# Moving the first pair's slot weights, four transfers, the expert ranks and GpSimd's affine in a two-layer GLA / mLSTM / mixture-of-experts step

## The chip, the core and the metric

The kernel runs on one core of one Trainium2 chip. The metric is the time of one execution on the device in microseconds (us), lower is better; the median of three runs before the change is 1139.62 us.

## What is computed

The reference is one inference step of a two-layer backbone over 384 tokens of width 1024: 128 context tokens and 256 latent tokens, which share all weights. Layer 0 mixes tokens by gated linear attention (GLA), layer 1 by an mLSTM; each mixer is followed by a normalisation with a scaled residual, and then by a mixture of experts. All is float32.

```
for l in (0, 1):
    h = x * (1 + scale) + shift                       # modulation from c, c_ctx
    x = layernorm(ALPHA * x + gate * mixer_l(h))      # GLA or mLSTM, 4 heads, chunks of 64
    h = x * (1 + scale') + shift'
    glog, elog = h @ w_group, h @ w_expert            # 4 groups of 8 experts
    two experts of the best group per token, weights comb
    y = sum over e of (silu(h @ w_gate[e]) * (h @ w_up[e]) * comb[:, e]) @ w_down[e]
    x = layernorm(ALPHA * x + gate' * y)
```

There are 32 experts per layer, each with 3 MB of weights; every expert's weights are read in each layer, 192 MB in all.

## The kernel before, in words

Five engines run lists of their own and meet by semaphores. The sync engine (SP) issues the weight transfers in pieces of 1 MB ([128 x 2048] float32) into `ring`, which has room for two experts of three pieces each: piece 0 and 1 are the two halves of gate and up weights, piece 2 is the down weights. TensorE (PE) multiplies, VectorE (DVE) and ScalarE (ACT) evacuate and compute, GpSimd (POOL) issues some transfers, does masks, and multiplies the normalised rows by the norm's gain and adds its bias.

**Ahead of the experts.** After the mixer's last head, `out_projection(l)` makes the mixer's output, the norm follows in three tiles of 128 tokens (`joined`, `hat`, `keep_hat` on DVE and ACT), and PE computes the router's logits. DVE picks two experts for each token in a long row of small instructions and signals `assign`. PE's `route(l)` turns `hT` back into rows of tokens tile by tile (L1164; ACT copies each tile out and stores it to `h_store`, L1746), then counts with small matmuls which place every token gets in the list of its expert (`ranks`). DVE builds one-hot rows from the slots (L2290, L2294; ACT does the second choice, L1755 to L1757), PE turns them into token numbers (`gather`, in three groups of 1, 2 and 3 blocks of 128 slots), DVE writes these as integers (`tokens_of`, L2284 to L2285), and POOL fetches the rows by six indirect transfers (L633) once all three tiles are stored (`h_out`). PE turns the fetched blocks (L1206) and ACT copies them into `xg`; when the first four blocks are there (`xg_first`) the experts begin.

**The experts.** They run in 16 pairs, each expert on one half of PE's columns. For each pair: DVE copies the pair's slot columns into `xs` (`bring_x`, L2335, after reading two offsets from memory into registers, L2338); PE does the first halves of gate and up (`up_first`, 16 matmuls at L1229), then the second (`up_second`); ACT applies SiLU (L1775), DVE multiplies (`keep_hidden`, L2370), PE turns (L1238), ACT copies (L1779), PE multiplies by the down weights in two halves (`down`, L1246). DVE makes the pair's slot weights (`pair_weights`, six instructions, L2422 to L2439) and, with ACT (`mix_gates`, L1802) and `mix_context` (L2382), one gate per slot; with it the down products are scaled out of PSUM (`gated`, L2375, signals `ya_sb` and `yb_sb`), split in two parts, and PE adds them back to the token tiles (`add_parts`, L1253). The first pairs are written out, pairs 2 to 14 are a loop. Bank 6 of PSUM holds the up products of one pair and then the first half of its down products, so `up_first` of pair 1 waits for `ya_sb` of pair 0.

For pair 1 three of the four up pieces go not to the ring but to tiles that are idle by then (`early_up`: `zT`, `hT`, `st0`; L545, L548). Overfull experts run as extra blocks at the end (one in layer 0, two in layer 1).

**The end of a layer.** `joined`, `hat` and `keep_hat` of the second norm (L1922, L1931 to L1936, L1950; ACT L1624 to L1636) give `hT` for the next layer. In layer 0, POOL's `affine(1)` (L623, L624) makes the next residual `xT` at the same time. Its two rows `ln_row` come with the gate rows by `bring_rows` (L612). Layer 1 begins with the gate products (L768), then a chain of small rows on DVE and ACT (L2087 to L2128, L1703 to L1715) beside the first head's projections.

DVE's list around pair 0, with L2449 as the last row of the list of extra blocks, is set by these lines:

```
keep_hidden(0)
bring_x(1)
pair_weights(0)
keep_y(0)
cut_y(0)
```

## Time and profile before

| what | us |
|---|---|
| runs: median of 3 (lowest, highest) | 1139.62 (1132.14, 1140.8) |
| the profiled execution, by itself | 1142.95 |
| its span in the trace | 1141.2 |
| PE busy in the span | 1047.4 (92%) |
| DVE busy | 515.7 (45%) |
| DMA bytes, mean rate | 328.08 MB, 287 GB/s |

The trace is of one execution; times in it are microseconds from the start of the span. A row of the timeline gives the start, the duration of the (merged) instructions, engine, line, operation, tiles written and read, the count, and in brackets how long the engine was idle ahead of it and what ended that. `region` is one large tile that many smaller ones share, so that several tiles show under that name. In the windows, PEclk is the granted clock of TensorE as a share of 2.4 GHz.

### The profile page before, as it was taken

The page shows a single profiled execution, that of the slowest core. Times are in us where ns is not written, and L with a number is a line of the kernel's source. Part 1 is how long each engine was busy: PE and PEld are TensorE (multiplying, and loading weights), DVE is VectorE, ACT ScalarE, POOL GpSimd, SP SyncE. Part 2 cuts the span into 40 slices and gives each one's busy share as a digit, 9 for nine tenths or more (in the row PEclk, how much of TensorE's full clock was granted, in tenths as well). Part 3 has the DMA queues.
Part 4 walks back from the last instruction along what each step waited for, and adds up shares of the span by engine and source line. Part 5 has one row for each costly group of instructions (what it writes and reads, how often), then busy time and mean ns, then how long its engine had stood idle before and what let it go on. Part 6 is the DMA issues. An engine that isn't in the chain of part 4 may idle for free.

```text
span 1141.2 us, 13425 instructions
## 1 busy us (share of the span) xinstructions
PE 1047.4 (92%) x4516; PEld 501.1 (44%) x4516; DVE 515.7 (45%) x1188; ACT 317.7 (28%) x546; POOL 97.3 (9%) x169
## 2 busy tenths in 40 slices
PE   6999999999988999999969999999978999999995
PEld 3444534444543333333435656645553433333442
DVE  2374232336553554555674123212765345555455
ACT  1343321222431222222233334341252122221223
POOL 4000000013230000000031000000430000000000
PEclk9999999999899999999989999999969999999998
DMA  9994447493598999999852313213468899999973
GB/s 368 421 398 184 194 194 271 172 412 145 235 359 337 416 419 421 422 422 420 347 223 117 128 58 138 74 37 119 167 256 369 312 420 422 418 418 422 422 306 115
DMA packets 51305, 328.08 MB, mean 287 GB/s; under 512 B 6144, under 2 KB 8784, under 8 KB 14528
## 3 DMA queue, kind: packets, MB, share of 16 engines
q1 hardware_dynamic: 44672, 299.92, 65.3%
q0 software_dynamic: 4832, 20.68, 4.8%
q10 hardware_dynamic: 1760, 6.94, 1.6%
q8 instruction: 24, 0.39, 0.1%
q14 instruction: 17, 0.14, 0.0%
HBM read 320.64 MB, written 6.88 MB: 287 GB/s over the span
## 4 chain that ended last, share of the span: by engine, by line
PE 60%; DMA 28%; DVE 5%; issue 3%; ACT 2%; SPq 2%; POOL 0%; DVEq 0%; ACTq 0%; POOLq 0%
PE bank L768 34%; DMA ring<-in_w_moe 22%; PE bank L1229 13%; DMA ring<-in_w_mod 4%; PE bank L794 3%; PE bank L1246 2%; PE bank L1253 2%; DMA ring<-in_w_out 1%; SPq L514 1%; PE bank L1288 1%; DVE zT L1919 1%; DMA region<-h_store,toki 1%; PE bank L1206 1%; DVE lstat L1922 1%; PE bank L1297 1%
## 5 line engine op out<-in xcount | busy, mean ns | idle before, releaser
L1229 PE MATMUL bank<-ring,region 128*64 128x512 f32 x976 | 225.3, 595 | 25.9 <-DMA ring<-in_w_moe 23.2
L768 PE MATMUL bank<-ring,hT 128*128 128x512 f32 x336 | 148.1, 596 | 0.0
L1229 PEld LDWEIGHTS bank<-ring,region 128*64 128x64 f32 x976 | 73.3, 137 | 147.5 <-issue 146.4
L1246 PE MATMUL bank<-ring,region 128*64 128x512 f32 x512 | 116.5, 598 | 0.9 <-ACT region L1779 0.9
L768 PEld LDWEIGHTS bank<-ring,hT 128*128 128x128 f32 x336 | 63.0, 190 | 77.8 <-issue 76.7
L768 PE MATMUL bank<-ring,region 128*128 128x512 f32 x192 | 85.4, 597 | 4.9 <-ACT region L1737 1.6
L1789 ACT ACTIVATE hi<-region 128x512 fp32r<-128x512 f32 x60 | 37.7, 630 | 169.8 <-DVE region L2375 169.8
L768 PE MATMUL bank<-hT,ring 128*128 128x384 f32 x224 | 77.5, 499 | 1.2 <-DMA ring<-in_w_in 1.2
L2370 DVE TENSOR_TENSOR region<-region,bank 128x256 f32<-128x256 f32 x32 | 13.5, 421 | 139.9 <-ACT region L1775 139.9
L1253 PE MATMUL bank<-hi,onehot 128*128 128x512 f32 x180 | 73.9, 410 | 0.0
L1253 PE MATMUL bank<-lo,onehot 128*128 128x512 f32 x180 | 70.6, 392 | 0.0
L2375 DVE TENSOR_TENSOR region<-bank,region 128x512 f32<-128x512 f32 x60 | 41.3, 691 | 49.8 <-PE bank L1246 49.6
L1246 PEld LDWEIGHTS bank<-ring,region 128*64 128x64 f32 x512 | 34.2, 137 | 66.8 <-issue 65.1
L1802 ACT ACTIVATE region<-region 128x1024 f32<-128x1024 f32 x30 | 34.4, 1148 | 93.3 <-DVE region L2439 93.3
L768 PEld LDWEIGHTS bank<-ring,region 128*128 128x128 f32 x192 | 35.5, 190 | 47.5 <-issue 42.8
L768 PEld LDWEIGHTS bank<-hT,ring 128*128 128x128 f32 x224 | 42.4, 194 | 30.9 <-issue 5.9
L1527 ACT ACTIVATE region<-bank 128x512 f32<-128x512 f32 x24 | 14.3, 596 | 127.0 <-PE bank L768 127.0
L768 PE MATMUL bank<-region 64*128 64x256 f32 (+6 forms) x264 | 47.8, 398 | 0.8 <-DVEq L1885 0.4
L1253 PEld LDWEIGHTS bank<-hi,onehot 128*128 128x128 f32 x180 | 33.8, 188 | 30.8 <-issue 22.7
L2335 DVE COPY region<-region 128x512 f32 x67 | 25.8, 425 | 44.2 <-issue 37.7
L2382 DVE SCALAR_TENSOR_TENSOR region<-region 128x1024 f32<-128x1024 f32 x30 | 38.4, 1280 | 2.4 <-ACT region L1802 2.4
L2198 DVE TENSOR_TENSOR region<-region,bank 128x384 f32<-128x384 f32 x8 | 4.4, 554 | 77.3 <-PE bank L768 77.1
(355 smaller groups left out, 1288.9 us busy)
## 6 DMA issues: line engine op xcount, KB each, us to landing
ring<-in_w_moe SPq DMA_DIRECT2D x195, 1024.0 KB, 8.6
ring<-in_w_mod SPq DMA_DIRECT2D x42, 1024.0 KB, 11.1
ring<-in_w_in SPq DMA_DIRECT2D x21, 1024.0 KB, 8.1
region<-in_w_mod SPq DMA_DIRECT2D x5, 1024.0 KB, 13.8
ring<-in_w_out SPq DMA_DIRECT2D x4, 1024.0 KB, 7.3
ring<-in_w_out SPq DMA_DIRECT2D x8, 512.0 KB, 7.5
region<-gate_store POOLq DMA_DIRECT2D x4, 1024.0 KB, 7.7
region<-in_lnrows POOLq DMA_DIRECT2D x4, 1024.0 KB, 10.6
```

The costliest lines, as they stand in the source:

```text
L768: ins = pe.matmul(out, lhsT, rhs, start=start, stop=stop, skip_group_check=True)
L794: ins = pe.matmul(b[c * P // CT:(c + 1) * P // CT, :], scT[:, k, :], w[:, c, :], start=k == 0, stop=k == KD - 1, skip_group_check=True)
L1229: ins = pe.matmul(bank[6][u * CAP:(u + 1) * CAP, :], xs[:, k, u * CAP:(u + 1) * CAP], places[u][:, at:at + 2 * DE], start=k == 0, stop=k = ...
L1246: ins = pe.matmul(bank[6 + y][u * CAP:(u + 1) * CAP, :], turned[:, f, u * CAP:(u + 1) * CAP], w, start=f == 0, stop=f == FE - 1, skip_grou ...
L1253: return pe.matmul(bank[2 * t + y][:, :], onehot[last][:, t * P:(t + 1) * P], part[last][:, c], start=False, stop=False, skip_group_check= ...
L1527: ins = f(both[:, :, 0:DV], o[:, :].rearrange("p (a c) -> p a c", a=2), ACT.Copy)
L1789: f(hi[0][:, c], ysb[:, 1, c], ACT.Copy).then_inc(S["y_cut"], 1)
L1802: f(mixed[last], gate_row[:, 1, :], ACT.Copy, scale=wsum[last][0]).then_inc(S["gate_mix"], 1)
L2335: return dve.tensor_copy(xs[:, :, u * CAP:(u + 1) * CAP], xg[:, :, bass.ds(off, CAP)])
L2370: dve.tensor_tensor(hid, sg, bank[6][:, DE:2 * DE], ALU.mult).then_inc(S["hid_ready"], 1)
L2375: return dve.tensor_tensor(ysb[:, 1, c], b, mixed[last][:, c], ALU.mult)
L2382: dve.scalar_tensor_tensor(out=mixed[last], in0=gate_row[:, 0, :], scalar=wsum[last][1], in1=mixed[last], op0=ALU.mult, op1=ALU.add).then_ ...
```

## The change

It moves work; what is computed stays.

- DVE makes `pair_weights(0)` ahead of `keep_hidden(0)`; ACT's `mix_gates(0)` goes ahead of its `keep_hidden(0)`. The two offsets of a pair are read (`places_of`) ahead of the product that `bring_x` stands behind, in the loop too.
- SP: of the three early pieces for pair 1, the one into `zT` is issued when the norm is done, the one into `st0` in layer 0 behind the first turned half tile and in layer 1 at once, and only the one into `hT` still waits for the last fetched block. The 1 MB mLSTM state (`st_ml`) is loaded behind the extra blocks of layer 0 and not between pairs 2 and 3.
- POOL: `bring_rows` is cut in two; `ln_row` of the second norms is fetched when the layer's last down pieces have landed. `affine(1)` waits until `hT` is whole.
- PE: the ranks come ahead of the turning of the third tile; the three residual products (`add_input`, L1280) come between the groups of token numbers.
- DVE: `tokens_of(0)` stands ahead of the second group's one-hot rows.

```diff
@@ sync @@
+                def into_states():
+                    sp.wait_ge(S["heads_done"], l + 1)
+                    if l == 0:
+                        sp.wait_ge(S["pj_ready"], PJ_ROUTE + 1)
+                    sp.wait_ge(landed[0][1], 16 * (g0 // G + 1))
+                    sp.dma_start(early_up[2], A["w_moe"][(l * NE + G) * 3 + 1]).then_inc(landed[0][1], 16)
+                def into_features(u):
+                    sp.wait_ge(landed[u][0], 16 * (g0 // G + 1))
+                    sp.dma_start(early_up[u], A["w_moe"][(l * NE + G + u) * 3]).then_inc(landed[u][0], 16)
+                if l == 1:
+                    into_states()
                 sp.wait_ge(S["x_new"], NT * (2 * l + 1))
                 for half in (S["ht_a"], S["ht_d"]):
                     sp.wait_ge(half, NT * (2 * l + 1))
+                into_features(0)
+                if l == 0:
+                    into_states()
                 sp.wait_ge(rows_at[SC - 1], 16 * (l + 1))
...
+                into_features(1)
...
                 bring(2, 1, 1)
-                if l == 0:
-                    sp.dma_start(st0[:, :, :], A["st_ml"]).then_inc(S["state_in"], 16)
...
+                if l == 0:
+                    sp.dma_start(st0[:, :, :], A["st_ml"]).then_inc(S["state_in"], 16)
                 sp.wait_ge(used[2], g0 + NE)
@@ gpsimd @@
+            def bring_affine(x):
+                if x % 2:
+                    for u in range(G):
+                        pool.wait_ge(last_down[u], 16 * (x // 2 + 1))
                 pool.dma_start(ln_row[:, :, :], A["lnrows"][x:x + 1].broadcast_to([P, 2, D])).then_inc(S["rows_in"], 16)
             def affine(x):
                 pool.wait_ge(S["rows_in"], 32 * (x + 1))
+                if x % 2:
+                    pool.wait_ge(S["ht_a"], NT * (x + 1))
+                    pool.wait_ge(S["ht_d"], NT * (x + 1))
@@ tensor @@
+                turn_tokens(0)
+                turn_tokens(1)
                 pe.wait_ge(S["assign"], l + 1)
...
                 ins.then_inc(S["ranks"], 1)
+                turn_tokens(2)
             def gather(l):
-                add_input(l, EARLY_SUMS)
...
+                    if n < 2:
+                        add_input(l, (EARLY_SUMS[0:1], EARLY_SUMS[1:])[n])
@@ scalar @@
                 gate(0)
+                mix_gates(0)
                 keep_hidden(0)
-                mix_gates(0)
@@ vector @@
-                    if n:
-                        tokens_of(n - 1)
+                    if n != 1:
+                        tokens_of(n // 2)
...
+                off = places_of(1)
                 dve.wait_ge(S["list_row"], l + 1)
...
-                dve.wait_ge(S["rows_in"], 32 * (2 * l + 2))
+                dve.wait_ge(S["rows_in"], 32 * (2 * l + 1) + 16)
+                dve.wait_ge(S["xg_ready"], l + 1)
+                pair_weights(0)
                 keep_hidden(0)
-                bring_x(1)
-                pair_weights(0)
+                bring_x(1, off)
                 keep_y(0)
                 cut_y(0)
+                off = places_of(2)
                 keep_hidden(1)
-                bring_x(2)
+                bring_x(2, off)
                 with dve.Fori(2, NPAIR - 1) as i:
+                    off = places_of(i + 1)
                     keep_hidden(i)
-                    bring_x(i + 1)
+                    bring_x(i + 1, off)
```

Line numbers differ between the two versions, since lines were added above. DVE's list around pair 0 of layer 0 reads before (the row with `sg_ready` is `keep_hidden(0)`, the loads from `offi` are the pair's offsets, the last two rows are the first two of `pair_weights(0)`):

```order
L2449 SCALAR_TENSOR_TENSOR colx<-bank,colx 128x11 [waits dve_step]
L2370 TENSOR_TENSOR region<-region,bank 128x256 [waits dve_step,sg_ready,rows_in]
L2338 TENSOR_LOAD offi
L2338 ISA x2
L2338 TENSOR_LOAD offi
L2338 ISA x2
L2335 ISA [waits gu_ready,xg_ready]
L2335 COPY region<-region 128x8x64
L2335 ISA
L2335 COPY region<-region 128x8x64
L2422 COPY pcol<-colq 128x1
L2424 SCALAR_TENSOR_TENSOR region<-region,pcol 128x384 [waits cw_step]
```

and DVE's list at the same place now:

```order
L2483 SCALAR_TENSOR_TENSOR colx<-bank,colx 128x11 [waits dve_step]
L2455 COPY pcol<-colq 128x1 [waits dve_step,xg_ready,rows_in]
L2457 SCALAR_TENSOR_TENSOR region<-region,pcol 128x384 [waits cw_step]
L2459 SCALAR_TENSOR_TENSOR region<-region,pcol 128x384
L2462 TENSOR_TENSOR region<-region 128x384 [waits cw_step]
L2471 TENSOR_REDUCE region<-region 128x1 [waits cw_step]
L2472 TENSOR_REDUCE region<-region 128x1
L2403 TENSOR_TENSOR region<-region,bank 128x256 [waits sg_ready]
L2366 ISA [waits gu_ready,xg_ready]
L2366 COPY region<-region 128x8x64
```

The six rows of the slot weights stand ahead of the product that waits for SiLU, and the two offset loads have gone from between that product and the copies.

PE's list in `route` of layer 0, before (the first two rows turn the third tile, the rows with `mb` are the ranks, the last is the residual products):

```order
L1164 MATMUL bank<-ident,hT 128x128 [waits pj_free]
L1164 MATMUL bank<-ident,hT 128x128 x3
L768 MATMUL bank<-mb,trib 128x32 [waits assign]
L768 MATMUL bank<-mb,onesb 128x32
L768 MATMUL bank<-mb,trib 128x32
L768 MATMUL bank<-mb,onesb 128x32 x2
L768 MATMUL bank<-mb,trib 128x32
L768 MATMUL bank<-mb,onesb 128x32 x3
L1280 MATMUL bank<-xT,alpha_i 128x512 [waits x_new] x3
```

and PE's list there now (L820 is a modulation piece):

```order
L794 MATMUL bank<-mb,trib 128x32 [waits assign]
L794 MATMUL bank<-mb,onesb 128x32
L794 MATMUL bank<-mb,trib 128x32
L794 MATMUL bank<-mb,onesb 128x32 x2
L794 MATMUL bank<-mb,trib 128x32
L794 MATMUL bank<-mb,onesb 128x32 x3
L1191 MATMUL bank<-ident,hT 128x128 [waits pj_free]
L1191 MATMUL bank<-ident,hT 128x128 x3
L1191 MATMUL bank<-ident,hT 128x128 [waits pj_free]
L1191 MATMUL bank<-ident,hT 128x128 x3
L820 MATMUL bank<-region,scT 32x512 [waits late_at]
```

The whole third tile stands behind the ranks, and the residual products are further down.

POOL's list at the end of layer 0, before (the two rows after `acc_done` write ones, then the affine begins):

```order
L737 MEMSET keep 128x3
L740 MEMSET region 128x3 [waits acc_done]
L740 MEMSET region 128x3
L623 TENSOR_TENSOR xT<-zT,region 128x1024 [waits hat_d,hat_a,rows_in]
L624 TENSOR_TENSOR xT<-xT,region 128x1024 [waits pool_step]
```

and POOL's list there now:

```order
L761 MEMSET keep 128x3
L635 DMA region<-in_lnrows 128x2048 [waits last_down1,last_down0]
L765 MEMSET region 128x3 [waits acc_done]
L765 MEMSET region 128x3
L646 TENSOR_TENSOR xT<-zT,region 128x1024 [waits hat_a,ht_d,hat_d,ht_a,rows_in]
```

The fetch of `ln_row` stands there with its wait, and the affine's first instruction waits for both halves of `hT`.

## Rows read from the trace of the kernel before

**Rows 1.** Chain of waits that ended last: start, us, what.

```profile
342.85 3.06 issue
345.92 8.80 PE bank L1229 x32
...
391.19 3.67 PE bank L1229 x16
395.56 10.39 DMA ring<-in_w_moe
406.08 3.67 PE bank L1229 x16
...
561.98 7.02 PE bank L1246 x32
...
584.15 1.31 DVE lstat L1922 x2
...
872.86 2.91 issue
875.77 8.80 PE bank L1229 x32
```

**Rows 2.** Timeline around pair 0 of layer 0: DVE, ACT, PE.

```profile
337.75 0.42 DVE L2370 TENSOR_TENSOR region<-region,bank 128x256 f32<-128x256 f32 x1 [3.11 <-ACT region L1775]
...
339.20 3.65 PE L1246 MATMUL bank<-ring,region 128*64 128x512 f32 x16 [0.47 <-ACT region L1779]
339.20 0.91 DVE L2335 COPY region<-region 128x512 f32 x2 [1.03 <-issue]
...
342.32 0.27 DVE L2439 TENSOR_REDUCE region<-region 128x1 f32<-128x128 f32 x1
342.63 1.15 ACT L1802 ACTIVATE region<-region 128x1024 f32<-128x1024 f32 x1 [3.48 <-DVE region L2439]
...
345.13 1.29 DVE L2375 TENSOR_TENSOR region<-bank,region 128x512 f32<-128x512 f32 x2
```

**Rows 3.** Windows of 2 us: busy PE, PEld, DVE, ACT, POOL, PEclk, DMA share, GB/s.

```profile
348.00:350.00 2.00, 2.00 (x6) 0.61 (x4) 1.90 (x6) 0.00 (x0) 0.00 (x0) 0.50 1.01 299
```

**Rows 4.** Timeline between pairs 1 and 2 of layer 0.

```profile
354.63 1.99 PE L1280 MATMUL bank<-xT,alpha_i 128*128 128x512 f32 x4
...
356.54 0.76 DVE L2335 COPY region<-region 128x512 f32 x2 [0.96 <-issue]
357.65 3.66 PE L1229 MATMUL bank<-ring,region 128*64 128x512 f32 x16 [1.03 <-DVE region L2335]
```

**Rows 5.** Timeline of the second norm of layer 0 and layer 1's first product.

```profile
586.37 0.16 DVE L1932 SCALAR_TENSOR_TENSOR lnb_t<-lmv,lstd 128x1 f32<-128x1 f32 x1
...
588.20 2.34 POOL L623 TENSOR_TENSOR xT<-zT,region 128x1024 f32<-128x1024 f32 x1
...
588.90 1.65 DVE L1932 SCALAR_TENSOR_TENSOR lnb_t<-lmv,lstd 128x1 f32<-128x1 f32 x1
...
593.46 2.10 DVE L1932 SCALAR_TENSOR_TENSOR lnb_t<-lmv,lstd 128x1 f32<-128x1 f32 x1
...
599.31 7.17 PE L768 MATMUL bank<-hT,modrows 128*128 128x384 f32 x16 [0.91 <-ACT hT L1636]
```

**Rows 6.** Timeline of layer 1's first gate rows on DVE and ACT.

```profile
625.95 0.94 DVE L2128 TENSOR_TENSOR region<-region 4x768 f32<-4x768 f32 x1
...
631.18 1.28 ACT L1715 ACT_TABLE_LOAD   x1
```

**Rows 7.** DMA issues, count, KB, us to landing: third tile's store, layer 0 (issued 307.38).

```profile
h_store<-region ACTq DMA_DIRECT2D x1, 512.0 KB, 4.0
```

**Rows 8.** Timeline of the gather: layer 0's first fetch, layer 1's last token numbers.

```profile
312.68 1.09 POOL L633 DMA_INDIRECT region<-h_store,toki  x1 [16.46 <-DVE toki L2285]
...
843.16 0.62 PE L768 MATMUL bank<-tokid,region 128*128 128x1 bf16 x18 [1.42 <-ACT region L1757]
```

**Rows 9.** DMA issues: the slowest fetch of affine rows, in layer 0.

```profile
region<-in_lnrows POOLq DMA_DIRECT2D x1, 1024.0 KB, 14.4
```

More of the change, by code:

```diff
@@ L541, in _ @@
                     sp.wait_ge(half, NT * (2 * l + 1))
+                into_features(0)
+                if l == 0:
+                    into_states()
                 sp.wait_ge(rows_at[SC - 1], 16 * (l + 1))
-                for u in range(G):
-                    sp.wait_ge(landed[u][0], 16 * (g0 // G + 1))
-                    sp.dma_start(early_up[u], A["w_moe"][(l * NE + G + u) * 3]).then_inc(landed[u][0], 16)
-                sp.wait_ge(S["heads_done"], l + 1)
-                sp.wait_ge(landed[0][1], 16 * (g0 // G + 1))
-                sp.dma_start(early_up[2], A["w_moe"][(l * NE + G) * 3 + 1]).then_inc(landed[0][1], 16)
+                into_features(1)
                 for u in range(G):
@@ L742, in _ @@
                 else:
-                    bring_rows(3)
+                    bring_gates(3)
+                    bring_affine(3)
             pool.wait_ge(S["fin_state"], DEPTH * H + 1)
@@ L1158, in route, with turn_tokens @@
             def route(l):
-                for t in range(NT):
+                def turn_tokens(t):
                     for q in range(2):
@@ L2335, in take, with places_of, bring_x @@
                     return dve.tensor_copy(xs[:, :, u * CAP:(u + 1) * CAP], xg[:, :, bass.ds(off, CAP)])
-                def bring_x(i):
-                    off = [dve.value_load(offi[0:1, bass.ds(i * G + u, 1)], min_val=0, max_val=NS) for u in range(G)]
+                def places_of(i):
+                    return [dve.value_load(offi[0:1, bass.ds(i * G + u, 1)], min_val=0, max_val=NS) for u in range(G)]
+                def bring_x(i, off):
                     if isinstance(i, int) and i < 2:
```

13 lines of the change are left out of this document (8 added, 5 removed).

## The prediction

> **What bounds the kernel now.** I read the chain of waits first, because the page's 92% for PE is a mean over stages with different limits. The chain shows two kinds of stage. From the fifth expert pair on, every pair repeats two rows: a wait for a 1 MB weight transfer and 16 up products [rows 1]; from 391.19 to 406.08 that is 14.89 us a pair. PE's own work is shorter: two times 3.66 us of up products, 3.65 of down products [rows 1, 2, 4] and twelve row additions that fit in the 10.39 us of the transfer row beside the second up half. So there the weight stream is the limit, and its end moves only if its start moves, or if bytes leave it. Before that, in pairs 0 to 2, the chain lies on PE itself, and it has a hole: "issue" 3.06 us in layer 0, 2.91 us in layer 1, each followed by 32 up products that take 8.80 us [rows 1], where twice 3.66 is 7.3.
>
> The timeline around pair 0 then shows what the hole is [rows 2]. The down products start at 339.20 and their 16 take 3.65, so PE is done at 342.85. The next up products write bank 6, and DVE takes the first half of the down products out of it only at 345.13. DVE comes so late because it first makes pair 0's slot weights: they begin behind the copies of 339.20 and end at 342.59 (342.32 and 0.27), then ACT's mixing takes 1.15 and DVE's own a little more. Earlier, ahead of the product at 337.75, DVE had stood idle for 3.11 us.
>
> Third I looked at the layer boundary [rows 5]: a tiny DVE instruction (128 x 1) that took 0.16 us at 586.37 takes 1.65 and 2.10 us once GpSimd's affine runs. The first of these ends at 590.55, and GpSimd's instruction ends at 590.54 (588.20 and 2.34).
>
> **The change part by part.** All sums are against the profiled execution, 1142.95 us, which is 3.3 us over the median of the runs; the gain is then taken from the median.
>
> *Slot weights of pair 0.* Six instructions, 2.5 us from 340.1 to 342.59 [rows 2], move into the 3.11 us idle ahead of 337.75. They fit with 0.6 us to spare; the gate row and the list rows that they read must be there, and the wait for these is now ahead of the product. ACT's 1.15 us of mixing then falls while PE turns, and costs its copy about 0.1 us. DVE's own mixing stands behind the copies and ends near 340.4, before the first down half is made, so bank 6 is free near 342 and PE goes on at 342.9. That takes away 3.06 and 2.91 us less some 0.1 each: 5.8 us. The 8.80 us of up products behind the hole are slow because the granted clock there is 0.50, that is 1.2 GHz [rows 3], after PE had stood still; without the hole I take 7.3 us, a gain of 1.5 in each layer, 3.0 us. Bounds of that: nothing, if the clock falls for another reason, and 3.0.
>
> *Offsets read early.* Between pair 1 and 2, PE's additions take 1.99 us from 354.63, but the next up products begin at 357.65, since DVE's copies stand behind 0.96 us of "issue" [rows 4], the two offset loads. With them ahead, the copies end about 1 us sooner and the additions cover the rest: 3.02 becomes 2.05, or 0.95 a layer, 1.9 us. In the loop DVE waits for SiLU anyway and the weight stream is the limit, so there it gives nothing; if that cover were gone it would be 0.96 us a pair.
>
> *What this does to the stream.* All pieces that pair 3 and later ones need are issued when PE gives a place of the ring free, so the stream's steady part starts as much sooner as PE reaches pair 2. I carry the gain of pairs 0 to 2 through to the end of each layer in full: 5.8 + 3.0 + 1.9 = 10.7 us. The bound from below is that transfers take the hole's place (first rival).
>
> *Affine behind the norm.* The two held instructions lose 1.65 + 2.10 - 2 x 0.16 = 3.4 us [rows 5]. ACT's copies of the last tile are next; following the tiles through with 0.16 us in place of both, the first gate product starts 2.9 us sooner than 599.31. Those 16 products take 7.17 us, partly at the lower clock, and a shorter wait can put more of them there: up to 0.7 us. I take 2.5 us, bounds 0 and 3.4. The affine, 6 instructions of 2.34 us and some 15 us in all, now runs beside layer 1's gate rows. Their DVE chain ends at 626.89 (625.95 and 0.94), and ACT turns to it at 631.18 [rows 6], so 4.3 us are free.
>
> *Moved transfers.* The mLSTM state and one affine fetch leave the first pairs, where PE is the limit: no gain by themselves, but they keep the shorter hole free. The affine rows are now asked for when the last down pieces land, before the second half of the 7.02 us of down products at 561.98, and DVE asks for them at 584.15 [rows 1]: some 18 us against 14.4 at worst [rows 9]. Nothing is lost. In layer 1 two extra blocks give more room. The pieces into zT and st0 are there long before pair 1. SP has nothing behind the new waits that is due earlier.
>
> *Ranks, token numbers, gather.* In layer 0 the ranks come about 1 us earlier, and token numbers of block 0 some 2 us earlier. But the first fetch, at 312.68 [rows 8], also needs the third tile's store, issued at 307.38 and landing 4.0 later, at 311.4 [rows 7]. So at most 0.8 us can be won there, and the st0 piece now runs just ahead of that store. The Trainium skill, "DMA: Bandwidth & Descriptors", section "Issuing engines are not separate DMA queues", says that transfers of all engines run on the same 16 DMA engines and interleave; by that the store would land later by up to the time of one piece, and the gather would lose where the earlier token numbers promise a gain. In layer 1 the ranks were not late, and turning the third tile behind them delays ACT by some 2 us; the last token numbers at 843.16 already waited for ACT [rows 8], so the last fetches come about 1 us later, of which the slow turning there hides a part. I take a loss of 0.5 us for both layers together; bounds are a gain of 1.6 and a loss of 4.6 us (a piece of about 2.5 us ahead of the store in layer 0, ACT's 2.1 in layer 1).
>
> Sum: 10.7 + 2.5 - 0.5 = 12.7 us; 1142.95 becomes 1130.3, and from the median of 1139.6 that is 1127.0 us.
>
> **The rivals.**
>
> *A transfer takes the hole's place.* At 348 to 350 the DMA share is 1.01 [rows 3], and it is near that from 322 to 354. If the stream already limits pairs 1 and 2, the 5.8 and 3.0 us stay as waits for weights, and 1.9 + 2.5 - 0.5 = 3.9 us are left: 1135.7. Against it: pair 1's pieces were all there when its products began in the row after the hole, and up to 4 MB (about 10 us of the stream) leave this stretch in layer 0, 3 MB in layer 1.
>
> *The boundary is paid back.* The held rows [rows 5] say that whoever comes second waits for the whole of the other's instruction. The affine then holds rows of layer 1's gate chain in the same way. If more than 4.3 us [rows 6] are lost there, PE's turning of the gate rows comes late and the 2.5 us are gone: 1129.5. The Trainium skill, "SBUF — State Buffer", section "Who interferes with whom", states this as a lock: a VectorE instruction with two inputs in SBUF contends with a GpSimd instruction that reads SBUF, and the one that issues second blocks fully. The trace agrees for the three cases in rows 5; no row shows the gate chain beside the affine.
>
> *More than forecast.* All of the boundary (3.4), and the gather's upper bound (a gain of 1.6): 10.7 + 3.4 + 1.6 = 15.7, or 1124 us.
>
> *Slower: the gather.* One mechanism, in the stretch from the third tile's turning to the first up products: the tile's store stands behind the ranks and behind early pieces, and the six fetches wait for all three stores. If the pieces also share the DMA engines with the fetches, the price is 2.5 for a piece, 2.1 for ACT and some 0.5 for each of six fetches, 7.6 us a layer. From 6.6 us a layer it eats the other gains (13.2); at 7.6 the time is 1141.6. Against it: the zT and st0 pieces are asked for before the fetches begin, and only hT's comes behind them.
>
> *It does not do what it says.* The order shows that the slot weights and the loads did move; but if the hole is not bank 6 (the row says only "issue"), the stall stays and the time is near 1136, as in the first rival.
>
> **How the numbers follow.** Forecast 0.50, with its own range of 1124 to 1130; transfers or another stall in the hole's place 0.20; boundary paid back 0.15; more than forecast 0.11; gather 0.04. The range leaves out the gather and what lies beyond the best case: 1121 to 1135. About 1% (11.4 us, so 1128.2) is what a measurement of this kernel can tell from no change. Faster by over 1% are the upper rival, about 0.8 of the forecast and some of the paid-back boundary (0.11 + 0.40 + 0.07): 0.58. Slower by over 1% would need the gather twice as dear as I can price it: 0.02. The rest, 0.40, lies within 1%.
>
> **What would show it.** Right: in the chain no "issue" ahead of the 32 up products of pair 1 in either layer, and these at 7.3 us; DVE's product behind the six slot-weight rows still within 0.1 us of SiLU; up products of pair 2 some 2.05 us behind pair 1's; the small instructions of the second norm at 0.16 us each, and the affine behind them; the loop still at 14.9 us a pair. Wrong: a wait for a transfer or for another engine in place of the hole, the clock at 0.50 in pair 1 all the same, gate rows of layer 1 late, or the first up products of a layer coming later behind the norm than before by more than 2 us.

## The result, and the profile after

The changed kernel takes 1137.06 us in the median of 20 runs; the kernel before, run as often, takes 1143.46. The ratio is 0.9943, with a 95% interval from 0.9924 to 0.9962: 6.5 us less, and not below 4.3 or above 8.7. The forecast was 12.7 us less and 1127.0 us. So the direction was right, the gain came half as large, and the time lies above the range. A part of that is the base: the three runs that were shown had a median of 1139.62, 3.8 us below that of the twenty.

The profiled execution took 1134.62 us, with a span of 1132.9. Its chain of waits, the pieces that answer to [rows 1, 4] (start, us, what; L1260 are the up products, L1277 the down products, L1311 the residual products, L1328 the extra block's down products, L794 at 591.50 the gate products):

```profile
340.92 3.65 PE bank L1277 x16
344.58 6.87 PE bank L1260 x32
351.44 1.91 PE bank L1311 x4
353.36 3.65 PE bank L1260 x16
...
566.94 8.73 DMA ring<-in_w_moe
575.81 1.95 PE bank L1328 x8
...
591.50 38.90 PE bank L794 x96
...
864.63 3.65 PE bank L1277 x16
868.28 6.87 PE bank L1260 x32
875.15 1.91 PE bank L1311 x4
877.13 3.65 PE bank L1260 x16
```

The hole is gone in both layers: 340.92 and 3.65 end at 344.57, and the 32 up products begin at 344.58. They take 6.87 us where they took 8.80 [rows 1], and the next pair follows 1.91 us behind them where it was 3.02 [rows 4]. New is a transfer in the chain at the end of layer 0, ahead of the extra block's down products.

The timeline around pair 0, beside [rows 2]:

```profile
338.96 0.28 DVE L2472 TENSOR_REDUCE region<-region 128x1 f32<-128x128 f32 x1
...
339.34 1.14 ACT L1833 ACTIVATE region<-region 128x1024 f32<-128x1024 f32 x1
339.47 0.42 DVE L2403 TENSOR_TENSOR region<-region,bank 128x256 f32<-128x256 f32 x1 [0.23 <-ACT region L1806]
339.81 0.76 DVE L2366 COPY region<-region 128x512 f32 x2
...
342.98 0.69 DVE L2408 TENSOR_TENSOR region<-bank,region 128x512 f32<-128x512 f32 x1 [1.18 <-PE bank L1277]
```

The slot weights end at 339.24, ahead of the product; the mixing runs beside the copies; and DVE takes the first down half out of bank 6 at 342.98, before PE needs the bank at 344.57. It now waits for PE and not PE for it. The window behind it, beside [rows 3] (busy PE, PEld, DVE, ACT, POOL, PEclk, DMA share, GB/s):

```profile
345.00:347.00 2.00, 2.00 (x13) 0.59 (x10) 1.97 (x6) 0.63 (x1) 0.00 (x0) 1.00 0.96 299
```

The granted clock is 1.00, the higher level, where it was 0.50.

The layer boundary, beside [rows 5]:

```profile
587.60 0.16 DVE L1963 SCALAR_TENSOR_TENSOR lnb_t<-lmv,lstd 128x1 f32<-128x1 f32 x1
...
591.50 2.34 POOL L646 TENSOR_TENSOR xT<-zT,region 128x1024 f32<-128x1024 f32 x1 [7.66 <-ACT hT L1667]
591.50 7.98 PE L794 MATMUL bank<-hT,modrows 128*128 128x384 f32 x16 [1.79 <-ACT hT L1667]
...
601.51 3.96 POOL L646 TENSOR_TENSOR xT<-zT,region 128x1024 f32<-128x1024 f32 x1 [0.24 <-POOL xT L647]
601.52 1.75 DVE L2118 TENSOR_TENSOR region<-region,tiny 4x1536 f32<-4x1536 f32 x1 [10.39 <-ACT region L1734]
```

All three small rows of the norm take 0.16 us, and the affine starts with the gate products. Where a DVE row of layer 1's gate chain with two inputs in SBUF meets it, at 601.52, it is GpSimd that pays in this trace: 3.96 us for an instruction that takes 2.34. In other traces it is the DVE row (see the affine's wait below).

Then the places where time was lost. In layer 0 the third tile's store, issued at 306.74, beside [rows 7, 8] (DMA issues: engine, count, KB, us to landing):

```profile
h_store<-region ACTq DMA_DIRECT2D x1, 512.0 KB, 6.8
```

and the fetch that stands behind it in the timeline:

```profile
313.85 1.06 POOL L656 DMA_INDIRECT region<-h_store,toki  x1 [16.52 <-DMA h_store<-region]
```

The store needs 6.8 us and not 4.0, and the first fetch now waits for the store, no longer for the token numbers. Layer 1's route in the timeline, beside [rows 8]:

```profile
829.45 0.26 DVE L2297 TENSOR_TENSOR mb<-region 128x96 bf16<-128x96 f32 x1
...
832.01 0.60 ACT L1775 ACTIVATE region<-bank 128x512 f32<-128x512 f32 x1 [0.26 <-PE bank L1191]
...
832.99 1.28 ACT L1779 ACT_TABLE_LOAD   x1 [0.39 <-ACT region L1775]
...
837.18 3.76 PE L1311 MATMUL bank<-xT,alpha_i 128*128 128x512 f32 x4
...
838.30 1.25 ACT L1788 ACTIVATE region<-region,onet 128x1152 bf16<-128x1152 bf16 x1
...
840.73 0.67 PE L794 MATMUL bank<-tokid,region 128*128 128x1 bf16 x18
...
842.14 0.94 POOL L656 DMA_INDIRECT region<-h_store,toki  x1 [1.95 <-DVE toki L2316]
```

ACT copies the third tile out until 832.61, so its table load and its one-hot rows come late; the last token numbers start 11.02 us behind the end of the row that writes `mb` (829.71), where it was 7.27 before, and the fourth fetch waits for them. The extra block of layer 0:

```profile
569.84 1.95 PE L1319 MATMUL bank<-ring,region 128*64 128x256 f32 x16
571.95 1.95 PE L1319 MATMUL bank<-ring,region 128*64 128x256 f32 x16 [0.16 <-DMA ring<-in_w_moe]
...
575.81 1.94 PE L1328 MATMUL bank<-ring,region 128*64 128x512 f32 x8 [0.54 <-DMA ring<-in_w_moe]
```

and the transfers issued there:

```profile
ring<-in_w_moe SPq DMA_DIRECT2D x3, 1024.0 KB, 8.7
st<-in_st_ml SPq DMA_DIRECT2D x1, 1028.0 KB, 10.5
region<-in_lnrows POOLq DMA_DIRECT2D x1, 1024.0 KB, 5.1
```

PE waits twice for the extra block's weights, which it did not before, when the three pieces issued there landed 6.3 us behind their issue.

### The profile page after: what moved, and what is told of

It is laid out like the page before. It is cut to its first block, busy times and chain, and to the rows that moved or that the text cites. A ratio compares the mean times of both kernels' runs of the same rounds, so it can differ in the third digit from the quotient of the medians.

```text
span 1132.9 us, 13417 instructions
## 1 busy us (share of the span) xinstructions
PE 1044.0 (92%) x4516; PEld 497.9 (44%) x4516; DVE 510.0 (45%) x1188; ACT 316.9 (28%) x546; POOL 100.2 (9%) x169
## 4 chain that ended last, share of the span: by engine, by line
PE 57%; DMA 26%; DVE 9%; ACT 4%; issue 2%; SPq 1%; PEld 0%; DVEq 0%; PEldq 0%; ACTq 0%
PE bank L794 34%; DMA ring<-in_w_moe 23%; PE bank L1260 13%; PE bank L1277 2%; PE bank L820 2%; PE bank L1284 1%; DMA ring<-in_w_out 1%; SPq L515 1%; DVE zT L1950 1%; PE bank L1311 1%; DMA ring<-in_w_mod 1%; PE bank L836 1%; DVE lstat L1953 1%; PE bank L1319 1%; DVE region L2078 1%
## 5 line engine op out<-in xcount | busy, mean ns | idle before, releaser
L1260 PE MATMUL bank<-ring,region 128*64 128x512 f32 x976 | 225.4, 596 | 25.1 <-DMA ring<-in_w_moe 23.8
L794 PE MATMUL bank<-ring,hT 128*128 128x512 f32 x336 | 148.1, 596 | 0.0
L1260 PEld LDWEIGHTS bank<-ring,region 128*64 128x64 f32 x976 | 73.7, 137 | 146.9 <-issue 145.1
L1277 PE MATMUL bank<-ring,region 128*64 128x512 f32 x512 | 116.7, 598 | 1.2 <-ACT region L1810 0.9
L794 PEld LDWEIGHTS bank<-ring,hT 128*128 128x128 f32 x336 | 62.9, 190 | 77.8 <-issue 76.8
L794 PE MATMUL bank<-ring,region 128*128 128x512 f32 x192 | 85.4, 597 | 4.8 <-ACT region L1768 1.6
L794 PE MATMUL bank<-hT,ring 128*128 128x384 f32 x224 | 75.8, 490 | 1.6 <-DMA ring<-in_w_in 1.6
L1277 PEld LDWEIGHTS bank<-ring,region 128*64 128x64 f32 x512 | 34.3, 137 | 67.2 <-issue 65.7
L794 PEld LDWEIGHTS bank<-ring,region 128*128 128x128 f32 x192 | 35.5, 190 | 47.4 <-issue 42.8
L794 PEld LDWEIGHTS bank<-hT,ring 128*128 128x128 f32 x224 | 41.6, 190 | 30.5 <-issue 4.7
L1558 ACT ACTIVATE region<-bank 128x512 f32<-128x512 f32 x24 | 14.3, 596 | 126.0 <-PE bank L794 126.0
L794 PE MATMUL bank<-region 64*128 64x256 f32 (+6 forms) x264 | 47.8, 398 | 0.8 <-DVEq L1916 0.4
L2438 DVE TENSOR_TENSOR lo<-region,hi 128x512 fp32r<-128x512 f32 x60 | 38.6, 684 | 0.0
```

Source lines behind the costliest of these rows:

```text
L794: ins = pe.matmul(out, lhsT, rhs, start=start, stop=stop, skip_group_check=True)
L1260: ins = pe.matmul(bank[6][u * CAP:(u + 1) * CAP, :], xs[:, k, u * CAP:(u + 1) * CAP], places[u][:, at:at + 2 * DE], start=k == 0, stop=k = ...
L1277: ins = pe.matmul(bank[6 + y][u * CAP:(u + 1) * CAP, :], turned[:, f, u * CAP:(u + 1) * CAP], w, start=f == 0, stop=f == FE - 1, skip_grou ...
L1558: ins = f(both[:, :, 0:DV], o[:, :].rearrange("p (a c) -> p a c", a=2), ACT.Copy)
L2438: ins = dve.tensor_tensor(lo[0][:, c], ysb[:, 1, c], hi[0][:, c], ALU.subtract)
```

## The experiments

A total is given as a median, and as its ratio to the kernel before, measured beside it, with a 95% interval in brackets. The intervals of all versions that have the new slot weights overlap, so the totals cannot tell these versions apart. Each run also gives one trace, in which the stages can be read apart even where the totals scatter (the kernel before ran between 1132 and 1151 us). Four stages, each as the distance between two rows of the timeline: *pairs 0 to 2*, from the first up products of pair 0 to those of pair 2; *extra block*, from its up to its down products (the first of two in layer 1); *boundary*, from the extra block's down products to layer 1's first gate product; *behind mb*, from the end of DVE's row that writes `mb` to the layer's first up products. Us, layer 0 / layer 1:

| kernel | pairs 0 to 2 | extra block | boundary | behind mb |
|---|---|---|---|---|
| before | 32.40 / 32.32 | 5.41 / 5.41 | 19.15 | 20.26 / 19.37 |
| before, again (e_before2) | 32.34 / 30.62 | 5.41 / 5.41 | 19.16 | 19.33 / 19.03 |
| before with slot weights and offsets (e_slots) | 26.58 / 26.76 | 5.41 / 5.41 | 19.17 | 20.56 / 19.12 |
| before with the affine's wait (e_affine) | 30.69 / 32.33 | 5.41 / 5.41 | 15.71 | 20.59 / 19.48 |
| changed | 26.30 / 26.38 | 5.97 / 5.42 | 15.69 | 22.40 / 21.04 |
| changed, again (e_after2) | 26.31 / 26.38 | 6.16 / 5.78 | 15.70 | 23.30 / 21.06 |
| changed, route's order of before (e_route_back) | 26.30 / 26.38 | 6.03 / 5.62 | 15.70 | 23.56 / 19.14 |
| changed, early pieces of before (e_pieces_back) | 27.07 / 26.91 | 6.89 / 5.96 | 15.72 | 20.41 / 21.55 |
| changed, affine rows later (e_rows_late) | 26.29 / 26.38 | 5.41 / 5.62 | 15.71 | 21.57 / 20.70 |
| changed, third tile first (e_turn_back) | 26.30 / 26.38 | 6.24 / 5.52 | 15.70 | 23.78 / 19.22 |
| changed, residual products first (e_sums_back) | 26.30 / 26.48 | 5.40 / 5.41 | 15.72 | 22.11 / 22.52 |
| all three back (e_best) | 26.78 / 26.38 | 5.41 / 6.13 | 15.72 | 21.18 / 19.11 |
| and layer 1's rows early (e_best2) | 26.50 / 26.38 | 5.41 / 5.40 | 15.71 | 21.74 / 19.44 |

**The changed kernel and the kernel before once more.** No edit.

> The changed kernel once more, nothing edited. Theory A (variation): two stretches of layer 1 that the change touches little were longer after than before only by chance, the mixer (first product of weights with scores to the router's logits: 172.68 against 171.06 us) and the stretch from pair 2 to the extra block (219.80 against 217.69). Then this trace shows them within 0.8 us of before, and the routes (38.30 and 36.89 us from logits to first up products) and pairs 0 to 2 (26.30 and 26.38) within 0.4 us of the first trace. Rival B (the change does it): 172.7 and 219.8 again, within 0.5. Total against before: 0.994 in both, 6 to 7 us.

> The kernel before once more, one look. Theory A (routes, mixer and starts vary from execution to execution with the clock): layer 0's route between 36.4 and 38, layer 1's between 33 and 37, pairs 0 to 2 at 32.4 and 32.3, boundary 19.15, all as in the first trace; first product of layer 1's gate rows to the router's logits between 220 and 224.5. Rival (the order of the old route is steady): 37.6 and 35.2 within 0.3.

The changed kernel: 1136.77 us (8 runs), ratio 0.9926 [0.9891, 0.9961]. The mixer took 171.10 us and the stretch from pair 2 to the extra block 217.65: both longer only by chance in the first trace. But layer 0's route took 40.60 us from the logits to the up products, 2.3 more than in the first trace, so there "within 0.4" missed. The kernel before, one run of 1140.37 us, gave 35.15 and 33.23 us for the routes of layers 0 and 1, which had been 37.63 and 35.23; layer 0's is below the range that was expected, and so are layer 1's pairs 0 to 2 with 30.62 us. Most of that spread lies ahead of `mb`, at times at the lower clock; counted from `mb` layer 1's route keeps within 0.45 us in the four traces with the order and the pieces of before. And the hole behind pair 0 does not always come with the lower clock. In the chain of e_before2, layer 1, the 32 products behind it take 7.10 us; the granted clock there is 1.00. At the same place of its layer 0 it is 0.50 for the first 2 us, and they take 8.75. The rows of layer 1:

```profile
870.48 2.91 issue
873.39 7.10 PE bank L1229 x32
```

**Slot weights, mixing and offsets alone.**

```diff
                 gate(0)
+                mix_gates(0)
                 keep_hidden(0)
-                mix_gates(0)
...
+                off = places_of(1)
...
+                dve.wait_ge(S["xg_ready"], l + 1)
+                pair_weights(0)
                 keep_hidden(0)
-                bring_x(1)
-                pair_weights(0)
+                bring_x(1, off)
...
```

> The kernel before with the edits of DVE and ACT around pair 0 alone: slot weights and mixing ahead of the product, offsets read early. Theory A: pairs 0 to 2 take 26.4 us in both layers (32.4 and 32.3 before), routes stay at 37.6 and 35.2, the layer boundary (extra block's down products to first gate product) at 19.15; total 11 to 12 us less than before, ratio 0.990. Rival (transfers take the hole's place when the mLSTM state and the early pieces are not moved): pairs 0 to 2 at 29 us or more, or the stretch from pair 2 to the extra block longer by 2 us than the 217.1 of before; total 4 to 8 us less, ratio 0.994 to 0.996.

1137.11 us (11 runs), ratio 0.9932 [0.9908, 0.9957]: 7.8 us less. The stage shows the full gain, 32.4 to 26.58 and 32.3 to 26.76, so theory A holds for it; the total is less than the 11 to 12 that it promised, by more than the interval allows for 0.990. Against the mean of the three traces of the old order, 31.8 us in either layer, the stages gain 10.2 us, and that the interval just allows (up to 10.5). The rival is there in small. In the chain a transfer stands behind pair 1's products where the changed kernel has PE:

```profile
342.31 7.05 PE bank L1229 x32
349.38 6.81 DMA ring<-in_w_moe
356.33 3.65 PE bank L1229 x16
```

That costs 0.3 and 0.4 us against the changed kernel in this one trace: so much do the moved transfers give the pairs here.

**The affine's wait alone.**

```diff
             def affine(x):
                 pool.wait_ge(S["rows_in"], 32 * (x + 1))
+                if x % 2:
+                    pool.wait_ge(S["ht_a"], NT * (x + 1))
+                    pool.wait_ge(S["ht_d"], NT * (x + 1))
```

> The kernel before with GpSimd's affine of the second norm waiting for the whole of hT, and nothing else. Theory A: the boundary takes 15.7 us instead of 19.15, the gate rows of layer 1 behind it are not late (gate product to first head 49.7), so 3.4 us less, ratio 0.997. Rival (paid back): the clock's fall at the first head then lies on its products, as in the changed kernel's mixer (172.7 instead of 171.1), and only 1.8 us are left, ratio 0.9985.

1141.42 us (12 runs), ratio 0.9967 [0.9941, 0.9994]. The boundary falls from 19.15 to 15.71 us, and its timeline has the small row of the last tile at 0.16 us, and what the affine meets later:

```profile
589.74 0.16 DVE L1935 SCALAR_TENSOR_TENSOR lnb_t<-lmv,lstd 128x1 f32<-128x1 f32 x1
...
593.64 2.34 POOL L626 TENSOR_TENSOR xT<-zT,region 128x1024 f32<-128x1024 f32 x1 [7.66 <-ACT hT L1639]
...
603.65 2.34 POOL L626 TENSOR_TENSOR xT<-zT,region 128x1024 f32<-128x1024 f32 x1 [0.24 <-POOL xT L627]
603.75 3.85 DVE L2090 TENSOR_TENSOR region<-region,tiny 4x1536 f32<-4x1536 f32 x1 [10.48 <-ACT region L1706]
...
613.73 20.87 PE L771 MATMUL bank<-ring,hT 128*128 128x512 f32 x48 [1.70 <-ACT region L1527]
```

The rival's sign does not point to the edit: the mixer's 172.73 us, which it named, stand also in e_slots and e_before2, which have no such wait. But the boundary is paid back in part all the same, by another way. From the gate product to the first head this trace took 51.68 us, where 49.7 was expected and the three traces without the wait took 49.3 to 50.1. The last three rows show why: a row of layer 1's gate chain on DVE, which takes 1.75 us alone, meets the affine, begins 0.10 us behind GpSimd's instruction and takes 3.85. It ends 1.61 us behind that instruction. ACT's gate rows wait for it, ACT's copy L1527 stands behind these in ACT's list, and PE waits 1.70 us for the copy.

The same DVE row was held in seven of the ten traces that have the wait. PE's idle time at this place goes with it:

| trace | the DVE row longer than 1.75 by | PE idle |
|---|---|---|
| e_affine | 2.10 | 1.70 |
| e_best | 1.97 | 1.57 |
| e_after2 | 1.73 | 1.32 |
| e_pieces_back | 1.71 | 1.31 |
| e_turn_back | 1.27 | 0.87 |
| e_route_back | 0.70 | 0.29 |
| e_sums_back | 0.59 | 0.19 |
| changed, e_rows_late, e_best2 | 0 | 0 |

So the slack at this place is 0.4 us, and the mean price of the ten traces 0.7 us. In e_rows_late and e_best2 a later row of the chain was held instead, by 1.5 us, and PE lost nothing by it. The ratio cannot tell: its interval holds the 0.997 of theory A and the 0.9985 of the rival.

**The route: its order, the pieces, and which part of the order.** First the order of PE's and DVE's route undone, with the pieces left early:

```diff
                 turn_tokens(0)
                 turn_tokens(1)
+                turn_tokens(2)
                 pe.wait_ge(S["assign"], l + 1)
...
-                turn_tokens(2)
             def gather(l):
+                add_input(l, EARLY_SUMS)
...
-                    if n < 2:
-                        add_input(l, (EARLY_SUMS[0:1], EARLY_SUMS[1:])[n])
...
-                    if n != 1:
-                        tokens_of(n // 2)
+                    if n:
+                        tokens_of(n - 1)
```

> The changed kernel with the order of its route undone on PE and DVE: third tile turned ahead of the ranks, residual products ahead of the token numbers, tokens_of as before; the early pieces stay where the change put them. Theory A: layer 1's route was lengthened by the third tile and the residual products and comes back to 35.2 us (36.9 with the change), layer 0's stays at 38 or goes to 39, since there the third tile's store, behind two early pieces, decides; total 1 to 2 us less than the changed kernel. Rival (the pieces are to blame in both layers): layer 1 stays near 36.9 and the total is that of the changed kernel.

1135.58 us (8 runs), ratio 0.9922 [0.9888, 0.9956]. From the logits the routes took 39.43 and 35.59 us, within 0.5 of theory A. Behind `mb`, layer 1 is back at 19.14 us, with the pieces where the change put them; layer 0 is not, 23.56. Then the pieces alone put back:

```diff
-                if l == 1:
-                    into_states()
...
+                sp.wait_ge(rows_at[SC - 1], 16 * (l + 1))
                 into_features(0)
-                if l == 0:
-                    into_states()
-                sp.wait_ge(rows_at[SC - 1], 16 * (l + 1))
                 into_features(1)
+                into_states()
```

> The changed kernel with all three early pieces of pair 1 issued where they were before, behind the last fetched block; the new order of the route stays. Theory A (two early pieces ahead of the third tile's store delay it and the fetches in layer 0; the reordered turning and residual products delay layer 1): the store lands 4 us or less behind its issue (7.1 with the change), layer 0's route falls from 38.3 and 40.6 us to about 37, layer 1's stays at 36.9; pairs 0 to 2 get 0 to 0.5 us longer (26.3). Total 1 to 3 us less than the changed kernel, ratio against before 0.991. Rival (the order of the route is what costs in both layers): layer 0's route stays at 38.3 or more, and the total is that of the changed kernel or more.

1136.64 us (12 runs), ratio 0.9932 [0.9902, 0.9963]. From the logits layer 0's route took 38.95 us, which by itself would speak for the rival; behind `mb` it is 20.41, that of the old order, and layer 1 stays at 21.55. Pairs 0 to 2 got 0.8 and 0.5 us longer, where 0 to 0.5 was expected, layer 0's extra block took 6.89 us, and the total is that of the changed kernel, so the 1 to 3 us that were expected do not show in it. The store of the third tile:

```profile
h_store<-region ACTq DMA_DIRECT2D x1, 512.0 KB, 4.4
```

In the six traces with early pieces it took 6.0 to 8.4 us (6.8 and 7.6 in the changed kernel), in the seven without 3.9 to 4.4. In all six the first fetch begins 0.28 us behind the store's landing. Behind `mb`, layer 0 took 21.6 to 23.8 us in these six, 22.8 in the mean, and 19.3 to 21.7 in the seven others, 20.6 in the mean, whichever order PE had. So layer 0's loss comes from the pieces, layer 1's from the order. Which part of the order, two more runs tell:

```diff
                 turn_tokens(1)
+                turn_tokens(2)
                 pe.wait_ge(S["assign"], l + 1)
...
-                turn_tokens(2)
```

> The changed kernel with the third tile turned ahead of the ranks again; the residual products stay between the groups of token numbers. All times from the end of DVE's row that writes mb. Theory A (ACT's second one-hot rows are late because ACT has to copy the third tile out first): in layer 1 they end at 7.2 us again (9.0 to 9.8 in three traces of the changed order), the last token numbers start at 7.3 to 9.3 us instead of 10.2 to 11.0, depending on how long the four residual products ahead of them take (2.0 at full and 3.8 us at half clock), and the first up products come at 19.1 to 20.4 us instead of 20.7 to 21.1. Rival (the residual products between the groups are what costs): the up products stay at 20.7 or later.

1136.12 us (5 runs), ratio 0.9931 [0.9904, 0.9958]. Layer 1 is back at 19.22 us. In its timeline, where `mb` ends at 832.90:

```profile
838.81 1.25 ACT L1788 ACTIVATE region<-region,onet 128x1152 bf16<-128x1152 bf16 x1
...
842.17 0.59 PE L794 MATMUL bank<-tokid,region 128*128 128x1 bf16 x18
```

ACT's last one-hot rows end 7.16 us behind `mb`, as expected; the last token numbers still start at 9.27, since four matmuls of the residual products stand ahead of them, and yet the up products are not late.

```diff
             def gather(l):
+                add_input(l, EARLY_SUMS)
...
-                    if n < 2:
-                        add_input(l, (EARLY_SUMS[0:1], EARLY_SUMS[1:])[n])
```

> The changed kernel with the residual products ahead of all token numbers again; the third tile is still turned behind the ranks. Same zero. Theory A: ACT's second one-hot rows of layer 1 still end at 9.0 to 9.8 us, the last token numbers follow them within 0.1 us, and the first up products come at 19.9 to 20.5 us: better than the changed kernel's 20.7 to 21.1 by the 1.2 us that the residual products stood ahead, worse than the 19.1 to 19.5 of the old order. Rival (residual products alone): 19.1 to 19.5.

1133.81 us (4 runs), ratio 0.991 [0.9881, 0.9939]. Layer 1 took 22.52 us, so both numbers missed, the rival's by more. In the timeline, with `mb` ended at 831.17:

```profile
833.23 4.73 PE L1310 MATMUL bank<-xT,alpha_i 128*128 128x512 f32 x6
...
837.79 0.22 PE L794 MATMUL bank<-tokid,region 128*128 128x1 bf16 x3
...
841.12 0.62 PE L794 MATMUL bank<-tokid,region 128*128 128x1 bf16 x18 [1.38 <-ACT region L1787]
```

Behind the third tile the six matmuls of the residual products hold up the first token numbers (6.62 us behind `mb`, 3.85 to 3.89 otherwise), and the last ones wait for ACT at 9.95. So the third tile behind the ranks is the cause; where the residual products stand only decides how much worse it gets.

**The fetch of the affine rows.**

```diff
-                    bring_affine(1)
                     pool.wait_ge(S["acc_done"], 1)
+                    bring_affine(1)
...
-                dve.wait_ge(S["rows_in"], 32 * (x + 1))
+                dve.wait_ge(S["rows_in"], 32 * x + (32 if l else 16))
```

> The changed kernel with the fetch of the second norm's affine rows in layer 0 moved behind the end of the residual sums (DVE then waits for the gate rows alone there), layer 1 as it is. Theory A (this 1 MB fetch takes its time from the extra block's weights, which are asked for 1.5 us behind it): extra block's up to down products take 5.41 us again instead of 5.97 to 6.16, with no wait for a transfer between; the boundary stays at 15.7 us, as the affine has slack; total 0.6 us less than the changed kernel, too little for the runs to show. Rival (the mLSTM state behind the extra block is to blame): 5.97 or more stays.

1133.22 us (7 runs), ratio 0.9908 [0.9873, 0.9942]. The extra block is back at 5.41 us, with ACT and not a transfer ahead of its down products, while the mLSTM state is issued where the change put it:

```profile
574.72 1.94 PE L1328 MATMUL bank<-ring,region 128*64 128x512 f32 x8 [0.37 <-ACT region L1859]
...
592.83 2.34 POOL L646 TENSOR_TENSOR xT<-zT,region 128x1024 f32<-128x1024 f32 x1 [9.20 <-DMA region<-in_lnrows]
```

The affine now waits for its rows, 9.20 us, and starts 2.4 us behind the gate products; the boundary stays at 15.71. The total is lower by more than 0.6, which seven runs cannot resolve. Over all traces, the extra block took 5.41 us wherever the rows were fetched late or as before. With the early fetch it took 5.40 to 6.89 us in layer 0 (six traces, 6.1 in the mean) and 5.41 to 6.13 in layer 1 (eight traces, 5.7); e_sums_back shows no loss in either layer, so the early fetch does not cost something every time.

**All parts that gave time back undone.** The three edits above together, and then layer 1's affine rows fetched behind the gather as before.

```diff
             def bring_affine(x):
-                if x % 2:
-                    for u in range(G):
-                        pool.wait_ge(last_down[u], 16 * (x // 2 + 1))
...
-                dve.wait_ge(S["rows_in"], 32 * (2 * l + 1) + 16)
+                dve.wait_ge(S["rows_in"], 32 * (2 * l + 1) + (32 if l else 16))
```

> All at once: the changed kernel with the route's order of before, the early pieces where they were, and the late fetch of the affine rows; the slot weights, the offsets, the affine behind the norm and the moved mLSTM state stay. Theory A (these parts gave back what the others gained): pairs 0 to 2 at 26.4 to 26.8, boundary 15.7, extra block 5.4, routes as in the traces with the old order (36.5 to 37.6 and 33.3 to 36.9); total 10 to 12 us less than before, ratio 0.990, and 3 to 4 us less than the changed kernel. Rival (the loss lies in the clock, which falls by chance or by what PE did before, not in these parts): ratio 0.994, as the changed kernel.

> The version with the route's order and the early pieces of before and the late affine rows in layer 0, and now layer 1's affine rows fetched behind the gather, as before the change. Theory A: layer 1's first extra block takes 5.41 us from up to down products (6.13 in the version with the late fetch), the rest as there: pairs 0 to 2 at 26.4 to 26.8, boundary 15.7, first up products 19.1 to 19.5 us behind mb in layer 1 and 19.3 to 21.2 in layer 0; ratio against before 0.988 to 0.990, which beats before and the changed kernel. Rival (the version's 0.988 was luck of six runs): 0.992 or more.

The first took 1130.27 us (6 runs), ratio 0.9879 [0.9832, 0.9925], the second 1133.91 (6 runs), 0.9899 [0.9866, 0.9932]. The stages are as expected but for two: layer 1's extra block was 6.13 us in the first, with the fetch issued beside its weights, and 5.40 in the second; layer 0's route behind `mb`, 21.74 in the second, was a little beyond its 21.2. Counted from the logits, layer 0 took 39.55 us in the first and not 36.5 to 37.6, with ranks that came 1.96 us behind `mb`; in the second they did so again. Both beat the kernel before. Against the changed kernel, measured at another time, they are 0.4 to 0.6% lower, and the intervals just touch that of its twenty runs (0.9924 to 0.9962) and overlap that of e_after2 (0.9891 to 0.9961) further. That they are faster than the changed kernel is likely, and not shown.

## Why the prediction was wrong

**The slot weights and the offsets: right.** Pairs 0 to 2 are shorter by 6.10 and 5.94 us against the profiled execution; 5.4 a layer were forecast. The stall was bank 6, and it went when DVE came earlier. The 1.5 us for the clock came out by luck: in four of six such stages with the old order the 32 products took 8.75 to 8.80 us, in two 7.10 with the hole still there, and 6.87 with the change. Over three traces of the old order the gain is 5.5 and 5.4 us.

**The stream: right, with a condition.** What the pairs won stayed until the layer's end: from pair 2 to the extra block the two traces of the change took 216.5 and 217.0 us in layer 0, 219.8 and 217.7 in layer 1, the three of the old order around pair 0 217.1 to 218.1 and 217.7 to 219.2. The first rival appears only where transfers were put back, at 0.3 and 0.4 us (e_slots) and 0.8 and 0.5 (e_pieces_back).

**The affine: the gain was right, the slack behind it was not.** The boundary gave 3.4 to 3.5 us and not 2.5, in every trace with the wait. The step "so 4.3 us are free" was read at the end of DVE's gate chain [rows 6]. PE depends on that chain much earlier, by the copy that stands in ACT's list behind the gate rows, and there 0.4 us are free. So the second rival came in part, in seven traces of ten: PE waited 0 and 1.3 us in the two traces of the change, 0.7 in the mean of ten. What is left, some 2.7 us, is near the 2.5 that was taken, by luck. In the first trace the row at 601.52 met the affine and GpSimd bore the wait. The Trainium skill, "SBUF — State Buffer", section "Who interferes with whom", says that of the two the one that issues second is blocked for the whole instruction of the other. In e_affine, where DVE came second by 0.10 us, its row of 1.75 us ended 1.61 us behind GpSimd's instruction, which agrees. In the first trace the 3.96 us agree in size (2.34 and most of 1.75), while the trace has the two starts 0.01 us apart.

**The step that failed first: "I take a loss of 0.5 us for both layers together".** Behind `mb` the route costs 2.2 us more in layer 0 (20.2 in the mean of four traces of before, 22.4 in three of the change) and 1.7 in layer 1 (19.25 and 20.9): 3.9, inside the bound of 4.6 that was given and far from the value that was taken. In layer 0 the text named the mechanism, the store behind early pieces, and gave it hardly any weight. The Trainium skill, "DMA: Bandwidth & Descriptors", section "Issuing engines are not separate DMA queues", was cited there, and the trace agrees: another engine's pieces took the store from 4.0 to 6.8 us. The gain set against it, ranks 1 us earlier, comes only in some executions: with the third tile ahead of them, layer 0's ranks follow `mb` by 0.06 us in five traces and by 1.42 to 1.96 in three (before, e_best, e_best2), with the new order by 0.06 to 0.32 in five. And with the pieces early it is lost, since the first fetch waits for the store. In layer 1 the text expected that the slow turning would hide a part of ACT's 2.1 us. In the first trace ACT was 2.7 us late and the last token numbers 3.75; 1.7 of these reached the up products. The rest was hidden elsewhere: the fourth fetch, which waits for these numbers, began 2.5 us later behind `mb` than before (12.4 and 10.0) and landed in 4.8 us instead of 5.7.

**The second: "Nothing is lost" for the affine rows.** Whether the rows come in time was worked out, and they did. Whom they come ahead of was not: the fetch is issued at 560.59, 1.5 us ahead of the extra block's weights, and costs 0.66 and 0.19 us in the means of the two traces of the change.

**The third: the base.** The sum was taken from the median of three runs, although the profiled execution lay 3.3 us above it. From the later median the same sum gives 1143.46 - 12.7 = 1130.8 us.

Of the 10.1 us between 1127.0 and 1137.06, 3.8 are this base and the rest is gain that did not come. Added up with the measured terms: -5.5 - 5.4 (pairs) - 3.5 (boundary) + 0.7 (PE behind the held gate row) + 2.2 + 1.7 (routes) + 0.7 + 0.2 (extra blocks) = -8.9 us. The runs show 6.5 (at most 8.7) and, in the second comparison, 0.9926 of 1144.01, or 8.5 (4.5 to 12.5). So some 0.4 to 2.4 us stay open. The stretch up to layer 0's logits, which no edit touches, took 288.75 and 288.90 us in the two traces of the change and 287.47 to 288.22 in before, e_before2, e_slots and e_affine, but 287.76 to 289.32 in the seven other versions. Whether that is chance in the clock or a cost spread over the rest was not settled.

## What to carry to other kernels

A transfer that is moved to an idle time must be looked at from behind: which small store or late weight is issued next, and who waits for it. Work put behind a chain on one engine also delays what another engine does with its result, here ACT's copies and through them the next link of the same chain. Slack is to be read at the first place where another engine needs the chain, not at its end: here 0.4 us and not 4.3. Before a term is taken from a stretch in which the clock moves, it is worth counting it from a point behind that movement, and from more than one execution.

## What the runs showed of the hardware

The granted clock in the same stretch of the same code differs between executions. At the start of layer 0's route, in windows of 4 us of the changed kernel:

```profile
293.00:297.00 4.00, 4.00 (x20) 1.99 (x19) 1.36 (x4) 1.50 (x4) 3.92 (x2) 0.58 1.01 426
```

and of e_rows_late, which has the same instructions up to there:

```profile
293.00:297.00 4.00, 4.00 (x35) 2.95 (x34) 1.37 (x4) 1.56 (x5) 3.79 (x2) 1.00 1.02 428
```

The granted clock (0.58 and 1.00, the last figure but two) is the difference: PE was busy throughout in both and did 20 matmuls in the first and 35 in the second. From the logits to the ranks layer 0 took between 14.3 and 20.3 us in the traces of this study. That is as large as the whole effect that was to be measured.
